# Pool takes 38 of 248 depthwise taps and three weight remainders; VectorE's running sums move to PSUM

**Trace summary.** The page is one execution under the profiler, slowest core; times in us unless marked ns, Lnnn a source line. Parts: engine busy times, 40 slices in busy tenths (PEclk is TensorE's granted clock), DMA queues, the critical chain, the costliest instruction groups (busy, mean ns, idle before and its releaser), DMA issues.

```text
span 1511.0 us, 19413 instructions
## 1 busy us (share of the span) xinstructions
PE 1470.2 (97%) x6957; PEld 1209.5 (80%) x6957; DVE 1165.6 (77%) x944; ACT 984.0 (65%) x844; POOL 43.2 (3%) x46
## 2 busy tenths in 40 slices
PE   7989999998999999999999999999999999999995
PEld 7968888887987778888888888888888888888874
DVE  5885444445796688888888888888888888888895
ACT  5765434434596567777777777777777777777773
POOL 0100000000000100000000000000000000001000
PEclk9999999999999999999999999999999999999998
DMA  9545555554321499999999999999999999999992
GB/s 312 173 162 167 187 175 193 179 182 137 129 84 43 159 311 371 356 374 382 363 367 383 365 361 388 365 356 385 380 349 384 380 353 371 387 367 356 391 387 95
DMA packets 219382, 438.56 MB, mean 290 GB/s; under 512 B 7966, under 2 KB 10014, under 8 KB 219344
## 3 DMA queue, kind: packets, MB, share of 16 engines
q1 hardware_dynamic: 214912, 425.75, 79.0%
q0 software_dynamic: 2896, 10.49, 1.7%
q10 hardware_dynamic: 1536, 1.80, 0.4%
HBM read 432.24 MB, written 5.77 MB: 290 GB/s over the span
## 4 chain that ended last, share of the span: by engine, by line
PE 78%; issue 15%; DVE 3%; ACT 2%; DMA 1%; POOL 1%; DVEq 0%; POOLq 0%; SPq 0%; ACTq 0%
PE ps L1330 24%; PE ps L1332 24%; PE ps L1331 24%; PE ps L1504 3%; PE ps L1432 2%; DVE w_lo L790 1%; ACT w_hi L427 1%; DMA y_rows<-normed_f 0%; DMA res<-in_x 0%; PE ps L1597 0%; PE ps L1386 0%; DVE xt_lo L812 0%; POOL xt_lo L403 0%; DVE rg L891 0%; PE ps L1513 0%
## 5 line engine op out<-in xcount | busy, mean ns | idle before, releaser
L790 DVE TENSOR_TENSOR w_lo<-raw,w_hi 128x2048 fp32r<-128x2048 f32 x404 | 922.3, 2294 | 252.1 <-ACT w_hi L427 251.9
L427 ACT ACTIVATE w_hi<-raw 128x2048 fp32r<-128x2048 f32 x404 | 773.9, 1919 | 347.9 <-PE ps L1332 342.1
L1330 PE MATMUL ps<-w_lo,xe_hi 128*128 128x512 f32 x896 | 360.5, 402 | 1.6 <-DVE w_lo L790 1.5
L1332 PE MATMUL ps<-w_hi,xe_hi 128*128 128x512 f32 x896 | 354.2, 395 | 0.0
L1331 PE MATMUL ps<-w_hi,xe_lo 128*128 128x512 f32 x896 | 354.0, 395 | 0.0
L1330 PE MATMUL ps<-w_lo,ht_hi 128*128 128x512 f32 x560 | 222.0, 396 | 2.6 <-DVE ht_lo L1129 1.4
L1332 PE MATMUL ps<-w_hi,ht_hi 128*128 128x512 f32 x560 | 221.9, 396 | 0.0
L1331 PE MATMUL ps<-w_hi,ht_lo 128*128 128x512 f32 x560 | 221.7, 396 | 0.0
L1330 PEld LDWEIGHTS ps<-w_lo,xe_hi 128*128 128x128 f32 x896 | 169.3, 189 | 42.4 <-DVE w_lo L790 5.5
L1332 PEld LDWEIGHTS ps<-w_hi,xe_hi 128*128 128x128 f32 x896 | 168.9, 188 | 39.6
L1331 PEld LDWEIGHTS ps<-w_hi,xe_lo 128*128 128x128 f32 x896 | 169.3, 189 | 36.8
(11 more groups left out here) (228 smaller groups left out, 1179.1 us busy)
## 6 DMA issues: line engine op xcount, KB each, us to landing
raw<-in_moe_w_gate_up SPq DMA_DIRECT2D x224, 1024.0 KB, 7.6
raw<-in_moe_w_down SPq DMA_DIRECT2D x112, 1024.0 KB, 7.4
raw<-in_ffn_w_gate_up SPq DMA_DIRECT2D x28, 1024.0 KB, 5.1
raw<-in_ffn_w_down SPq DMA_DIRECT2D x14, 1024.0 KB, 5.0
raw<-in_cnv_w_pw SPq DMA_DIRECT2D x12, 1024.0 KB, 5.1
raw<-in_rec_w_in SPq DMA_DIRECT2D x8, 1024.0 KB, 12.1
raw<-in_rec_w_out SPq DMA_DIRECT2D x4, 1024.0 KB, 5.3
y_rows<-normed_f POOLq DMA_DIRECT2D x7, 512.0 KB, 6.9
```

Source lines behind the costliest of these rows:

```text
L427: nc.scalar.activation(w_hi[:, part, :], raw[:, slot_n, :], ACT.Copy).then_inc(hi_ready, 1)
L790: nc.vector.tensor_tensor(w_lo[:, part, :], raw[:, slot_n, :], w_hi[:, part, :].bitcast(F32), ALU.subtract).then_inc(lo_ready, 1)
L1330: nc.tensor.matmul(dst, sh, ml, start=start, stop=False, skip_group_check=loose)
L1332: return nc.tensor.matmul(dst, sh, mh, start=False, stop=stop, skip_group_check=loose)
```

**Old kernel.**

- measured, median of 3: 1508.95 us
- the profiled execution's own time: 1513.28 us
- its span in the profile: 1511.0 us
- TensorE busy: 1470.2 us (97%)
- VectorE busy: 1165.6 us (77%)
- ScalarE busy: 984.0 us (65%)
- GpSimd busy: 43.2 us (3%)
- granted TensorE clock, mean: 0.993

**Reference program.**

```python
def conformer_conv_module(h, w_pw1, b_pw1, dw_w, dw_b, ln_g, ln_b, w_pw2, b_pw2):
    u = jnp.einsum("bsd,dn->bsn", h, w_pw1) + b_pw1
    val, gate = jnp.split(u, 2, axis=-1)
    u = val * jax.nn.sigmoid(gate)
    u = causal_depthwise_conv(u, dw_w, dw_b)      # 31 taps a channel
    u = layer_norm(u, ln_g, ln_b)
    u = jax.nn.silu(u)
    return jnp.einsum("bsn,nd->bsd", u, w_pw2) + b_pw2
```

**Change tried.** TensorE computes 12 taps of tiles 0 to 3 and 11 of tiles 4 to 7, 92 in all. GpSimd computes 10 taps each of tiles 4 and 5 and 9 each of tiles 6 and 7: it scales a slice of each tile of a pair, one instruction of 256 columns a tile, and adds both to the pair's sum in SBUF with one instruction of 512 columns. Then it computes the remainders of the units `U_PW2` to `U_PW2 + 2`. VectorE computes the other 118 taps; six and not four rounds of the head's taps stand ahead of the second gate behind unit `U_PW1 + 7`. From there on its running sums lie in PSUM banks 4 to 7, and it joins GpSimd's sums and TensorE's. The mean moves to bank 0.

```diff
--- before.py
+++ after.py
@@ -69,9 +69,11 @@
 
 LAST_BANKS = (6, 0)
 
-PE_TAPS = (14, 15)
-
-PE_TAP_LIST = [(k, i) for k in range(KT) for i in range(PE_TAPS[k // 4])]
+PE_TAPS = (12, 12, 12, 12, 11, 11, 11, 11)
+
+POOL_TAPS = (0, 0, 0, 0, 10, 10, 9, 9)
+
+PE_TAP_LIST = [(k, i) for k in range(KT) for i in range(PE_TAPS[k])]
 
 
 WIDE = NE - 1
@@ -202,6 +204,7 @@
         mean_t, centred, sq_ready, var_t, std_ready, ln_done, silu_c = (sem(n) for n in (
             "mean_t", "centred", "sq_ready", "var_t", "std_ready", "ln_done", "silu_c"))
         cz_hi, cz_lo = sem("cz_hi"), sem("cz_lo")
+        pool_scaled, pool_summed, pool_taps = sem("pool_scaled"), sem("pool_summed"), sem("pool_taps")
         xs_ready, xs_hi_r, xs_lo_r, xr_t, xr_out = sem("xs_ready"), sem("xs_hi_r"), sem("xs_lo_r"), sem("xr_t"), sem("xr_out")
         router_landed, router_ready, logit_rows_r = sem("router_landed"), sem("router_ready"), sem("logit_rows_r")
         logits_t, ranked, counted, exp_l, pick_r, pick_t, place_r = (sem(n) for n in (
@@ -353,6 +356,47 @@
             nc.gpsimd.memset(upad[:, :, 0:DW_TAPS - 1], 0.0).then_inc(consts, 1)
             nc.gpsimd.memset(mean_w[:], 1.0 / D).then_inc(consts, 1)
             nc.gpsimd.memset(ln_eps[:], LN_EPS).then_inc(consts, 1)
+
+            pool_sum, scaled = act_c, sq
+            n_scaled, n_summed = 0, 0
+            for pair in ((4, 5), (6, 7)):
+                pool.wait_ge(c_u, pair[1] + 1)
+                s = slice(pair[0], pair[1] + 1)
+                low, count = PE_TAPS[pair[0]], POOL_TAPS[pair[0]]
+
+                def scale(tap):
+                    for k in pair:
+                        dst = pool_sum[:, k, :] if tap == low else scaled[:, k - 4 * (tap % 2), :]
+                        nc.gpsimd.tensor_scalar(dst, upad[:, k, tap:tap + SEQ], colv[:, k, V_DW + tap:V_DW + tap + 1],
+                                                None, ALU.mult).then_inc(pool_scaled, 1)
+
+                scale(low)
+                scale(low + 1)
+                n_scaled += 4
+                for tap in range(low + 1, low + count):
+                    if tap + 1 < low + count:
+                        if tap > low + 1:
+                            pool.wait_ge(pool_summed, n_summed)
+                        scale(tap + 1)
+                        n_scaled += 2
+                        pool.wait_ge(pool_scaled, n_scaled - 2)
+                    else:
+                        pool.wait_ge(pool_scaled, n_scaled)
+                    if tap > low + 1:
+                        pool.wait_ge(pool_summed, n_summed)
+                    d = 4 * (tap % 2)
+                    ins = nc.gpsimd.tensor_tensor(pool_sum[:, s, :], pool_sum[:, s, :],
+                                                  scaled[:, pair[0] - d:pair[1] + 1 - d, :], ALU.add)
+                    n_summed += 1
+                    ins.then_inc(pool_summed, 1)
+                pool.wait_ge(pool_summed, n_summed)
+                nc.gpsimd.nop().then_inc(pool_taps, 1)
+
+            for u in range(U_PW2, U_PW2 + 3):
+                pool.wait_ge(lo_ready, u)
+                pool.wait_ge(hi_ready, u + 1)
+                nc.gpsimd.tensor_tensor(w_lo[:, u % PARTS, :], raw[:, u % RAW, :], w_hi[:, u % PARTS, :].bitcast(F32),
+                                        ALU.subtract).then_inc(lo_ready, 1)
 
             root_of_var(3)
             nc.gpsimd.memset(zeros[:].bitcast(F32), 0.0).then_inc(consts, 1)
@@ -969,52 +1013,77 @@
 
             tap_done = {}
 
-            def taps(ks, count):
+            def sums(k):
+
+                return ps[:, 4 + k % 4, (1 - k // 4) * SEQ:(2 - k // 4) * SEQ]
+
+            def taps(ks, count, src_sum, dst_sum):
 
                 for tap in count:
                     for k in ks:
                         src = upad[:, k, tap:tap + SEQ]
                         w = colv[:, k, V_DW + tap:V_DW + tap + 1]
                         if tap == DW_TAPS - 1:
-                            ins = nc.vector.tensor_scalar(dw[:, k, :], src, w, colv[:, k, V_DWB:V_DWB + 1], ALU.mult, ALU.add)
+                            ins = nc.vector.tensor_scalar(dst_sum(k), src, w, colv[:, k, V_DWB:V_DWB + 1], ALU.mult, ALU.add)
                         else:
                             dve.wait_ge(dve_step, tap_done[k])
-                            ins = nc.vector.scalar_tensor_tensor(out=dw[:, k, :], in0=src, scalar=w, in1=dw[:, k, :],
+                            ins = nc.vector.scalar_tensor_tensor(out=dst_sum(k), in0=src, scalar=w, in1=src_sum(k),
                                                                  op0=ALU.mult, op1=ALU.add)
                         ins.then_inc(dve_step, 1)
                         steps[0] += 1
                         tap_done[k] = steps[0]
 
+            def total(k):
+                return dw[:, k, :]
+
+            def join_pool(ks):
+
+                dve.wait_ge(pool_taps, ks[0] // 2 - 1)
+                for k in ks:
+                    dve.wait_ge(dve_step, tap_done[k])
+                    nc.vector.tensor_tensor(dw[:, k, :], act_c[:, k, :], sums(k), ALU.add).then_inc(dve_step, 1)
+                    steps[0] += 1
+                    tap_done[k] = steps[0]
+
             def join_taps(ks):
                 for k in ks:
                     dve.wait_ge(dve_step, tap_done[k])
-                    dve.wait_ge(diag_used, sum(PE_TAPS[n // 4] for n in range(k + 1)))
+                    dve.wait_ge(diag_used, sum(PE_TAPS[:k + 1]))
                     nc.vector.tensor_tensor(dw[:, k, :], dw[:, k, :], ps[:, k % 4, 0:SEQ], ALU.add).then_inc(dw_done, 1)
 
-            mine, mine_1 = ([*range(DW_TAPS - 1, PE_TAPS[g] - 1, -1)] for g in range(2))
+            def mine(k):
+                return [*range(DW_TAPS - 1, PE_TAPS[k] + POOL_TAPS[k] - 1, -1)]
+
             glu(0)
             dve.wait_ge(consts, 6)
             dve.wait_ge(c_u, 4)
             head, pairs = range(4), ((4, 5), (6, 7))
-            taps(head, mine[:1])
+            m = mine(0)
+            taps(head, m[:1], total, total)
             split_lo(U_PW1 + 6)
-            taps(head, mine[1:4])
+            taps(head, m[1:4], total, total)
             split_lo(U_PW1 + 7)
-            taps(head, mine[4:8])
+            taps(head, m[4:10], total, total)
             glu(1)
             dve.wait_ge(c_u, KT)
-            for u in range(U_PW2, U_PW2 + 3):
-                split_lo(u)
-            taps(head, mine[8:])
-            join_taps(head)
-            for ks in pairs:
-                taps(ks, mine_1)
-                join_taps(ks)
+            taps(head, m[10:11], total, sums)
+            taps(head, m[11:-1], sums, sums)
+            taps(head, m[-1:], sums, total)
+            join_taps(head[:2])
+            taps(pairs[0], mine(4)[:5], sums, sums)
+            join_taps(head[2:])
+            taps(pairs[0], mine(4)[5:], sums, sums)
+            taps(pairs[1], mine(6)[:4], sums, sums)
+            join_pool(pairs[0])
+            join_taps(pairs[0])
+            taps(pairs[1], mine(6)[4:], sums, sums)
+            join_pool(pairs[1])
+            join_taps(pairs[1])
 
             dve.wait_ge(mean_t, 1)
             for h in range(KT // 2):
                 s = slice(2 * h, 2 * h + 2)
-                nc.vector.tensor_tensor(dw[:, s, :], dw[:, s, :], ps[:, 4:5, 0:SEQ].broadcast_to([P, 2, SEQ]),
+                nc.vector.tensor_tensor(dw[:, s, :], dw[:, s, :], ps[:, 0:1, 0:SEQ].broadcast_to([P, 2, SEQ]),
                                         ALU.subtract).then_inc(centred, 1)
             dve.wait_ge(std_ready, 1)
             link(nc.vector.reciprocal(ln_rstd[:, :], ln_std[:, :]))
@@ -1033,6 +1102,7 @@
                 rest_z(k)
                 if k in (1, 3):
                     normalise(k // 2 + 2)
+            dve.wait_ge(lo_ready, U_PW2 + 3)
             split_lo(U_PW2 + 3)
             dve.wait_ge(bias_landed, 16)
             for t in range(TT):
@@ -1498,14 +1568,15 @@
                 pe.wait_ge(c_u, k + 1)
                 if k >= 4:
                     pe.wait_ge(dw_done, k - 3)
-                for i in range(PE_TAPS[k // 4]):
+                for i in range(PE_TAPS[k]):
                     n = PE_TAP_LIST.index((k, i))
                     pe.wait_ge(diag_ready, n + 1)
                     nc.tensor.matmul(ps[:, k % 4, 0:SEQ], diag[:, n % 4, :], upad[:, k, i:i + SEQ],
-                                     start=(i == 0), stop=(i == PE_TAPS[k // 4] - 1)).then_inc(diag_used, 1)
+                                     start=(i == 0), stop=(i == PE_TAPS[k] - 1)).then_inc(diag_used, 1)
+            pe.wait_ge(dw_done, 5)
             for k in range(KT):
                 pe.wait_ge(dw_done, k + 1)
-                ins = nc.tensor.matmul(ps[:, 4, 0:SEQ], mean_w[:], dw[:, k, :], start=(k == 0), stop=(k == KT - 1))
+                ins = nc.tensor.matmul(ps[:, 0, 0:SEQ], mean_w[:], dw[:, k, :], start=(k == 0), stop=(k == KT - 1))
             ins.then_inc(mean_t, 1)
             keep_clock(4, 7)
```

**Outcome.** Run time went up by 0.62%.

The changed kernel takes 1520.41 us (median of 4, 1519.76 to 1521.67) where the kernel before took 1509.59 us (median of 4, 1508.94 to 1510.5): 10.8 us more, a ratio of 1.0062, 95% interval 1.0049 to 1.0074. The profiled span went from 1511.0 to 1519.1 us.

A forecast was written before the change was run, and what follows sets the result against it. TensorE was taken to bound the kernel, VectorE level with it. TensorE alone would give 10 us, GpSimd's sums 5 us; between them, 1508.95 - 7 = 1502 us, range 1497.5 to 1508.

The forecast's parts named there:

- TensorE 10.1 us sooner: TensorE's depthwise taps: losing 24 taps leaves 92 x 0.419 = 38.6 us, ending at about 451.5 us, 10.1 us sooner.
- VectorE shorter too, and sums in PSUM at little cost: VectorE behind the second gate: 78 taps and 12 joins, 35.6 us, end near 448 us; PSUM sums cost little.
- GpSimd's sums in 44 us: GpSimd's taps: 17 adds at 1.2 us, 38 scalings at 0.55 us, some 3 us waits; end at about 456 us.
- Remainders on GpSimd delay nothing: GpSimd's three remainders after its sums: 4.8 us each, 14.3 us in all, ending near 470 us as the projection starts.
- The way to the other side: GpSimd and VectorE slow each other in SBUF: GpSimd's work 66 us, joins 17 us later, kernel about 1526 us.

**Why the prediction was wrong.**

The kernel became 10.8 us slower where 7 us faster was forecast. The main cause is the length of GpSimd's work: its sums of the 38 taps took 57.8 us, not 44, and were ready 20.3 us after VectorE had nothing left to do. With 26 taps on GpSimd, the other 12 given to VectorE and the rest of the change as it is, the kernel took 1504.04 us, 0.48% faster than the kernel before, which took 1511.06 us beside it; with all 38 taps, but each pair's two tensor_scalar scalings made one product of 512 columns, GpSimd's sums took 42.8 us and the kernel 1507.78 us, 0.21% faster than the same 1511.06 us. Below, the gate is the VectorE product that makes the input of the last four tiles' taps; the remainders are the three weight remainders that moved to GpSimd; the norm is VectorE's `sq<-dw,ln_rstd`.

- **TensorE 10.1 us sooner.** Right. Its taps end near 449.5 us, 40.5 us behind the start of the gate, where it was 50.9 us: 10.4 us less. It then waited 16.8 us for the last join.
- **VectorE shorter too, and sums in PSUM at little cost.** Right in the main. A tap takes 0.395 us with its sum in PSUM, 0.40 us with it in SBUF before. The last tap ends 38.5 us behind the start of the gate and four joins of some 0.37 us are left, so about 40 us, where the forecast's 448 us meant 37.4 us with the joins in it; 2.3 us of the difference are a wait for GpSimd's first pair of sums.
- **GpSimd's sums in 44 us (20.4 for the adds, 20.9 for the scalings, 3 for waits).** This is the step that failed. The adds were right: 17 of 1.27 us, 21.6 us. The 38 scalings were the mis-sized term: 0.92 us each, 34.9 us in all and not 20.9. The waits were about 1.3 us. The forecast scaled a product's time by its columns, which gave 0.60 us for 256, and then took something off because a scaling reads one tensor. GpSimd's tensor_scalar does not go by that: two of 256 columns take 1.83 us, one product of 512 columns with the weights broadcast takes 1.04 us. Whether the excess is a price of each tensor_scalar or of each of its columns was not tried; no run had one of another size.
- **Remainders on GpSimd delay nothing.** Wrong as well. They were ready in time for the projection that uses them, and 4.55 us each was near the forecast's 4.8. But while they ran they held up VectorE's norm: its first instruction took 2.93 us, not 0.70, and ended 0.57 us behind the third remainder. This was 2.2 us of the loss. It takes from the gain even when GpSimd's sums are in time: with the one-product scalings they took 42.8 us, less than the forecast's 44, and the kernel gained 3.3 us and not 7; there the norm's first instruction took 4.71 us, 4.0 us over its 0.70. No run had the sums in time and the remainders out of the norm's way, so it is not shown that these 4 us would all come back. The hold also hid the clock. In the changed kernel TensorE's granted clock fell to 0.50 in its 16.8 us wait; with 62 matmuls put into that wait, the mean and variance ran at the full clock again and ended sooner, and the kernel did not (1522.65 us, ratio 1.0078 against 1.0062), as the norm then waited for the same remainders on GpSimd.
- **The way to the other side.** The prediction named a slower result through GpSimd sums that last 66 us because GpSimd and VectorE slow each other. The measured 57.8 us lie nearer to that than to the forecast's 44, but not for that reason. In the changed kernel a pair of scalings takes 1.83 us beside a busy VectorE (417 us) and 1.83 us beside an idle one (463 us): no contention shows there. Only at the start of GpSimd's work does a little: its first pair took 1.99 us, beside the gate and four taps that still read their sums from SBUF (2.12 us in all, 0.53 us each).
- **Where the 10.8 us are.** From the gate to the norm's first result took 73.3 us, not 62.7. In it the last join came 8.3 us later than before (469.2 - 408.97 against 462.5 - 410.57), and the stretch from there to the norm's first result took 2.4 us more, its end set by the remainders.

The contention that the prediction feared exists where VectorE reads both its tensors from SBUF while GpSimd reads SBUF too. With VectorE's sums left in SBUF its taps took 0.63 us beside GpSimd and the kernel 1529.5 us. With the three remainders put back on VectorE, into its idle time, one pair of GpSimd's scalings took 8.30 us instead of 1.83, and the kernel 1525.54 us. In the Trainium skill, the page "SBUF — State Buffer", section "Who interferes with whom", says that a VectorE instruction with two SBUF inputs contends with a GpSimd instruction that reads SBUF, and that one with at most one SBUF input, outside the modes in which it uses both its ports, does not. The runs agree with both halves (0.63 us a tap and 8.30 us on one side, 0.395 us a tap and an unchanged 1.83 us on the other).

The Trainium skill's page "GPSIMD Engine Reference", section "Engine selection", puts two-input work on GpSimd at about twice VectorE's time and one-input work roughly at line rate. The adds agree with the first: 1.27 us for 512 columns, where VectorE takes 0.69 us. The scalings, which read one tensor and a scalar for each partition, do not bear out the second: 0.92 us for 256 columns, where VectorE's tensor_scalar takes 1.38 / 4 = 0.35 us, 2.6 times as long, and the measurement decides.

**What to carry to other kernels.**

Price work for another engine with a row of the same operation and shape on that engine, and if there is none, forecast both sides of the unknown: here 0.55 against 0.92 us, times 38, is 14 us, more than the whole loss of 10.8 us. When work is shared out between engines that meet in a join, the share of the engine with the least certain rate should be small enough that it ends first; 26 taps were a gain where 38 were a loss. And before idle time of VectorE or GpSimd is filled, look at what the other reads at that moment: an instruction with two SBUF operands can hold up the one that everything waits for.

**What the runs showed of the hardware.**

- GpSimd, float32: tensor_scalar with a scalar for each partition, 128x256, 0.92 us; tensor_tensor of two tiles, 1.27 us for 512 columns, 2.39 us for 1024, 4.55 us for 2048; tensor_tensor with one operand broadcast along the columns, 1.04 us for 512.
- A VectorE instruction that reads two tensors from SBUF and a GpSimd instruction that reads SBUF hold each other up. Where one side's instructions are long, the other is held for nearly all their time: three of VectorE's remainders in a row, 6.69 us, stretched two GpSimd scalings from 1.83 to 8.30 us, and GpSimd's third remainder of 4.6 us stretched a VectorE instruction of 0.70 us up to 4.71 us. Where VectorE's are taps of 0.40 us and GpSimd's last 0.92 to 1.27 us, the loss is partial and falls mostly on VectorE: its taps went from 0.395 to 0.63 us, and a GpSimd pair of scalings from 1.83 to 1.99 us.
- TensorE's granted clock was at 0.50, the 1.2 GHz level, from 458 to 474 us, the later part of the 16.8 us wait and the first matmuls behind it. The projection behind the held norm ran at that level from 485 to 487 us (0.43 us a matmul, then 0.23 us at 1.00). Keeping TensorE busy held the clock at 1.00 from 450 to 480 us and gained nothing in the kernel's time, as the next wait was on GpSimd.
